# Decoder trunk on eight cores: modulation, first norm, gate and step projections in one stage, and the short convolution's two half-chains interleaved

## Time and profile before

| | us |
|---|---|
| time before, median of 2 | 5215.85 (5182.04 and 5249.67) |
| the profiled execution's own time | 5032.46 |
| its span (slowest core 7; cores 4998.8 to 5030.9) | 5030.9 |
| modulation, to the start of the norm | 124 |
| norm of 32 tiles | 142 |
| step and gate projections | 129 |
| stage "x", first 42 us: load of the first weights, projection of the first two channel tiles | PE busy 30.62, DVE 16.70, granted clock 0.81 |
| stage "x", last 62 us | PE busy 27.55, DVE 49.97, granted clock 0.76 |
| projections of q, k and v, 400 us | PE busy 399.58, granted clock 0.99 |
| first TensorE work of all | begins at 36.25 |
| all 12 blocks of the modulation, DMA in their 124 us | 240 GB/s |

### The profile page before, as it was taken

How to read it: one execution, slowest core, us unless ns; L and a number is a source line. 1 busy time by engine, 2 the same in 40 slices (tenths; PEclk the granted TensorE clock), 3 DMA queues, 4 the chain that set the end, 5 groups by cost and what they waited for, 6 DMA issues and landing times.

```text
span 5030.9 us, 58932 instructions; the slowest of 8 cores (4998.8 to 5030.9 us)
## 1 busy us (share of the span) xinstructions
PE 3773.8 (75%) x19886; PEld 1905.4 (38%) x19886; DVE 1929.6 (38%) x2197; ACT 1569.7 (31%) x2659; POOL 718.4 (14%) x494
## 2 busy tenths in 40 slices
PE   6297778699854454437888869799964798548998
PEld 2143444344312222223444434455542343214556
DVE  0305777421177777724555521122212000242222
ACT  0534555211212222213444420223203332223433
POOL 0500000000023333300000003211103000251111
PEclk9598888899856666665555569899986899779999
DMA  7623333343432222155131355611154201745111
GB/s 238 166 118 76 59 58 86 86 110 106 119 106 60 60 60 60 44 128 169 60 115 58 91 101 153 136 59 55 55 182 132 43 26 44 162 129 122 56 43 47
DMA packets 386993, 475.09 MB, mean 94 GB/s; under 512 B 235216, under 2 KB 293520, under 8 KB 377488
## 3 DMA queue, kind: packets, MB, share of 16 engines
q1 hardware_dynamic: 313664, 360.60, 23.3%
q0 software_dynamic: 60560, 85.56, 9.7%
q10 hardware_dynamic: 12480, 25.17, 1.5%
HBM read 399.74 MB, written 139.80 MB: 107 GB/s over the span
## 4 chain that ended last, share of the span: by engine, by line
PE 65%; DVE 11%; DMA 7%; issue 7%; ACT 6%; POOL 2%; SPq 1%; DVEq 0%; ACTq 0%; POOLq 0%
PE pf2a_u L856 7%; PE pff_u L1244 6%; PE pff_u L1227 6%; PE pff_u L1232 6%; PE p_s_u L1048 5%; PE pfc_u L1133 4%; PE pf2d_u L895 4%; PE modps_u L1183 3%; PE pf_u L1095 3%; PE p_o_u L1077 2%; PE pf2b_u L841 2%; PE pf2d_u L916 2%; PE pf2d_u L907 2%; DVE Mt_u L1743 2%; PE p_o_u L1073 1%
## 5 line engine op out<-in xcount | busy, mean ns | idle before, releaser
L856 PE MATMUL pf2a_u<-hT_u,Wc_u 128*128 128x512 bf16 x1536 | 362.1, 400 | 15.4 <-DMA Wc_u<-hy_w_in 15.2
L1851 DVE TENSOR_TENSOR Pbl_u<-Ptl_u,Ep_u 128x512 bf16<-128x512 f32 x384 | 264.6, 692 | 273.3 <-ACT Ptl_u L1447 263.3
L1227 PE MATMUL pff_u<-hTf_u,Wg_u 128*128 128x384 bf16 (+1 forms) x2112 | 360.9, 314 | 7.6 <-ACT sgl_u L1615 4.5
L1668 DVE SCALAR_TENSOR_TENSOR acc_u<-raw_u,cw_u,acc_u 128x2048 f32<-128x2048 f32 x144 | 338.6, 2351 | 15.3 <-DVE acc_u L1668 0.5
L1447 ACT ACTIVATE Ptl_u<-p_s_u 128x512 f32<-128x512 f32 (+1 forms) x400 | 232.5, 585 | 354.9 <-PE p_s_u L1048 312.6
L1048 PE MATMUL p_s_u<-Qp_u,Kp_u 64*128 64x128 bf16 (+4 forms) x1520 | 327.2, 339 | 19.4 <-DMA Qp_u<-Qd 19.4
L1244 PE MATMUL pff_u<-Wd_u,hid_u 128*128 128x512 bf16 x1452 | 319.8, 379 | 0.0
L2003 DVE TENSOR_TENSOR hid_u<-sgl_u,pff_u 128x384 bf16<-128x384 f32 (+1 forms) x264 | 136.8, 520 | 447.0 <-PE pff_u L1232 348.7
L2065 POOL TENSOR_TENSOR Dm_u<-tri_u,dtAall_u 128x512 f32<-128x512 f32 x136 | 184.9, 1366 | 758.5 <-PE p_seg_u L943 527.6
L943 PE MATMUL p_seg_u<-Dm_u,ustr_u 128*128 128x512 f32 x272 | 220.2, 915 | 93.9 <-ACT Lt_u L1373 83.9
L1232 PE MATMUL pff_u<-hTf_u,Wub_u 128*128 128x384 bf16 (+1 forms) x1536 | 260.5, 313 | 0.0
(11 more groups left out here) (246 smaller groups left out, 5541.7 us busy)
## 6 DMA issues: line engine op xcount, KB each, us to landing
xt_u<-xe SPq DMA_DIRECT2D x49, 512.0 KB, 6.5
adaw_u<-ada_w SPq DMA_DIRECT2D x12, 2048.0 KB, 10.6
adaw_u<-ada_w ACTq DMA_DIRECT2D x12, 2048.0 KB, 10.4
XSB<-stg_u SPq DMA_DIRECT2D x80, 256.0 KB, 3.1
xsb_u<-XSB SPq DMA_DIRECT2D x32, 640.0 KB, 6.8
ZS<-zst_u SPq DMA_DIRECT2D x17, 1024.0 KB, 3.9
ztl_u<-ZS SPq DMA_DIRECT2D x17, 1024.0 KB, 10.0
X<-xn_u POOLq DMA_DIRECT2D x33, 512.0 KB, 5.6
```

The lines of the kernel that those rows point to most:

```text
L856: mm = pe.matmul(xb.pf[n % 5], xb.W[cbk % 2][:, k, ci * 128:(ci + 1) * 128], hT[:, k, tt * 512:(tt + 1) * 512], start=(k == 0), stop=(k == 7))
L1227: mm = pe.matmul(pg[:, 0:N], f.Wg[:, k, ft * 128:(ft + 1) * 128], f.hT[:, k, 0:N], start=(k == 0), stop=(k == 7))
L1668: dve.scalar_tensor_tensor(a, rw[:, kk + o:kk + o + 2048], xb.cw[:, ct * 4 + kk:ct * 4 + kk + 1], a, ALU.mult, ALU.add).then_inc(*C.up("xa ...
L1851: m = dve.tensor_tensor(Pb.rearrange("p (b i) -> p b i", b=2), Pt.rearrange("p (b i) -> p b i", b=2), grow(E[g], 1, [128, 2, 256]), ALU.mult)
```

```diff
--- before.py
+++ after.py
...
+        fr_order = list(range(OT0, 32)) + list(range(OT0))
         with ExitStack() as es:
+            fr = NS()
+            fr.Wz = sb(es, "Wz", [128, 8, 2048], BF16)
...
+            fr.wa = sbs(es, "adaw", 3, [128, 8, 256], F32)
+            fr.bt = sbs(es, "adab", 3, [128, 256], F32)
+            fr.gt = sb(es, "ngt", [128, 2, D], F32)
+            fr.xt = sbs(es, "xt", 4, [128, D], F32)
+            fr.hb = sbs(es, "n0hb", 4, [128, D], BF16)
+            fr.ss = sb(es, "n0ss", [128, 32, 4], F32)
+            fr.zst = sbs(es, "zst", 4, [128, 512], F32)
+            fr.dtb_b = sb(es, "dtb_b", [128, 32], F32)
+            fr.A_b = sb(es, "A_b", [128, 32], F32)
+            fr.pm = pss(es, "modps", 2, [128, 512], F32)
+            fr.pt = pss(es, "n0pt", 2, [128, 1024], BF16)
+            fr.pd = pss(es, "dtps", 2, [128, 512], F32)
+            fr.pz = pss(es, "zps", 2, [128, 512], F32)
...
+        x_tts = [list(range(8)) if ct < 20 else list(range(3, 8)) for ct in range(24)]
+        x_n = {}
+        for ct in range(24):
+            for tt in x_tts[ct]:
+                x_n[(ct, tt)] = len(x_n)
+        x_turn = [{1: 0, 3: 1, 5: 2, 7: 3} if ct < 20 else {4: 0, 5: 1, 6: 2, 7: 3} for ct in range(24)]
+
+        def x_span(ct, hv):
+            return (1536, 512) if ct >= 20 and hv == 0 else (hv * 2048, 2048)
...
+            def mod_load(c):
+                if c >= 3:
+                    sp.wait_ge(*C.at("modmm", 0, c - 3))
+                    sp.wait_ge(*C.at("modev", 0, c - 3))
+                sp.dma_start(out=fr.wa[c % 3], in_=wview(ada_w[0])[:, :, c * 256:(c + 1) * 256]).then_inc(*C.dma("d_am%d" % (c % 3), 0, c))
+                sp.dma_start(out=fr.bt[c % 3], in_=row(ada_b, 256, c * 256)).then_inc(*C.dma("d_am%d" % (c % 3), 0, c))
+
+            def norm_load(i):
+                if i >= 4:
+                    sp.wait_ge(*C.at("hb", "n0", i - 4))
+                t = fr_order[i]
+                sp.dma_start(out=fr.xt[i % 4], in_=xe[t * 128:(t + 1) * 128, :]).then_inc(*C.dma("d_xt%d" % (i % 4), i))
+
+            for c in range(8):
+                mod_load(c)
+                if c == 2:
+                    sp.dma_start(out=fr.gt[:, 0, :], in_=row(nmg, D)).then_inc(*C.dma("d_modv", 0))
+                    sp.dma_start(out=fr.gt[:, 1, :], in_=row(nfg, D)).then_inc(*C.dma("d_modv", 0))
+                    sp.dma_start(out=fr.dtb_b, in_=row(dtb, 32)).then_inc(*C.dma("d_dtc"))
+                    sp.dma_start(out=fr.A_b, in_=row(alog, 32)).then_inc(*C.dma("d_dtc"))
+            for i in range(4):
+                norm_load(i)
+            for i in range(32):
+                if i + 4 < 32:
+                    norm_load(i + 4)
+                if 2 <= i < 2 + NOT:
+                    j = i - 2
+                    for c4 in range(4):
+                        sp.wait_ge(*C.at("zev", j, c4))
+                        sp.dma_start(out=ZS[j * 128:(j + 1) * 128, c4 * 512:(c4 + 1) * 512], in_=fr.zst[c4]).then_inc(*C.dma("d_zs%d" % c4, j))
+                if 14 <= i < 17:
+                    mod_load(i - 6)
+                elif i >= 19:
+                    mod_load(i - 8)
...
+            def mod_product(c):
+                pe.wait_ge(*C.at("d_am%d" % (c % 3), 0, c))
+                if c >= 2:
+                    pe.wait_ge(*C.at("modev", 0, c - 2))
+                for k in range(8):
+                    mm = pe.matmul(fr.pm[c % 2][:, 0:256], csb[:, k, :], fr.wa[c % 3][:, k, :], start=(k == 0), stop=(k == 7))
+                mm.then_inc(*C.up("modmm", 0, c))
...
+            def steps(i):
+                t = fr_order[i]
+                pe.wait_ge(*C.at("hTn", "n0", i))
+                for k in range(8):
+                    mm = pe.matmul(fr.pd[t // 16][:, t % 16 * 32:(t % 16 + 1) * 32], hT[:, k, t * 128:(t + 1) * 128], fr.Wdt[:, k, :],
+                                   start=(k == 0), stop=(k == 7))
+                return mm
+
+            def gate(i):
+                t = fr_order[i]
+                for c4 in range(4):
+                    n = i * 4 + c4
+                    if n >= 2:
+                        pe.wait_ge(*C.at("zev", (n - 2) // 4, (n - 2) % 4))
                     for k in range(8):
+                        mm = pe.matmul(fr.pz[n % 2], hT[:, k, t * 128:(t + 1) * 128], fr.Wz[:, k, c4 * 512:(c4 + 1) * 512],
                                        start=(k == 0), stop=(k == 7))
+                    mm.then_inc(*C.up("zmm", i, c4))
+
+            for c in range(8):
+                mod_product(c)
+            turn(0)
+            turn(1)
+            pe.wait_ge(*C.at("d_Wz"))
+            for i in range(32):
+                mm = steps(i)
+                if i == 31:
+                    mm.then_inc(*C.up("dtmm"))
+                if i < NOT:
+                    gate(i)
+                else:
+                    mod_product(i - 9)
+                if i + 2 < 32:
+                    turn(i + 2)
+            mod_product(23)
...
+            def x_turned(ct, tb):
+                i = ct * 4 + tb
+                if tb % 2 == 0:
+                    pe.wait_ge(*C.at("xc", ct, tb // 2))
+                if i >= 2:
+                    pe.wait_ge(*C.at("stg", (i - 2) // 4, (i - 2) % 4))
+                for j in range(8):
+                    b = tb * 8 + j
+                    tr = pe.transpose(xb.pt[tb % 2][:, j * 128:(j + 1) * 128], xb.xc[ct % 2][:, b * 128:(b + 1) * 128], identb)
+                tr.then_inc(*C.up("xtr", ct, tb))
+
+            for ct in range(24):
                 cbk, ci = divmod(ct, 4)
                 if ci == 0:
                     pe.wait_ge(*C.at("d_Wc%d" % (cbk % 2), cbk))
+                for tt in x_tts[ct]:
+                    n = x_n[(ct, tt)]
                     if n >= 5:
                         pe.wait_ge(*C.at("xev", n - 5))
                     for k in range(8):
                         mm = pe.matmul(xb.pf[n % 5], xb.W[cbk % 2][:, k, ci * 128:(ci + 1) * 128], hT[:, k, tt * 512:(tt + 1) * 512],
                                        start=(k == 0), stop=(k == 7))
                     mm.then_inc(*C.up("xmm", n))
+                    if 0 <= ct - 2 < 20 and tt in x_turn[ct]:
+                        x_turned(ct - 2, x_turn[ct][tt])
...
+            def square(i):
+                act.wait_ge(*C.at("d_xt%d" % (i % 4), i))
+                if i == 0:
+                    act.wait_ge(*C.at("ssz", "n0"))
+                if i >= 4:
+                    act.wait_ge(*C.at("ntr", "n0", i - 4))
+                act.activation(fr.hb[i % 4], fr.xt[i % 4], AF.Square, accum_out=fr.ss[:, i, 0:1]).then_inc(*C.up("sq", "n0", i))
+
+            def rstd(i):
+                act.wait_ge(*C.at("sv", "n0", i))
+                act.activation(fr.ss[:, i:i + 2, 2], fr.ss[:, i:i + 2, 1], AF.Ln).then_inc(*C.up("lnv", "n0", i))
+                act.wait_ge(*C.at("lnv", "n0", i))
+                act.activation(fr.ss[:, i:i + 2, 3], fr.ss[:, i:i + 2, 2], AF.Exp, scale=-0.5).then_inc(*C.up("rstd", "n0", i))
+
+            def gate_silu(j):
+                for c4 in range(4):
+                    act.wait_ge(*C.at("zmm", j, c4))
+                    if j >= 1:
+                        act.wait_ge(*C.at("d_zs%d" % c4, j - 1))
+                    act.activation(fr.zst[c4], fr.pz[(j * 4 + c4) % 2], AF.Silu).then_inc(*C.up("zev", j, c4))
+
+            for i in (0, 2):
+                square(i)
+                square(i + 1)
+                rstd(i)
+            for i in range(0, 32, 2):
+                if i + 4 < 32:
+                    square(i + 4)
+                    square(i + 5)
+                    rstd(i + 4)
+                for j in (i, i + 1):
+                    if j < NOT:
+                        gate_silu(j)
...
+            def x_silu(ct, hv):
+                o, w = x_span(ct, hv)
+                if hv == 0 and ct >= 18:
+                    act.wait_ge(*C.at("d_bc%d" % (ct % 2), ct - 2))
+                if hv == 0 and 2 <= ct < 22:
+                    act.wait_ge(*C.at("xtr", ct - 2, 3))
+                act.wait_ge(*C.at("xa", ct, hv, 3))
+                act.activation(xb.xc[ct % 2][:, o:o + w], xb.acc[hv][:, 0:w], AF.Silu).then_inc(*C.up("xc", ct, hv))
+
+            act.wait_ge(*C.at("rawz"))
+            for ct in range(24):
                 if ct >= 2:
                     act.wait_ge(*C.at("xa", ct - 2, 1, 3))
+                for tt in x_tts[ct]:
+                    n = x_n[(ct, tt)]
                     act.wait_ge(*C.at("xmm", n))
                     dst = xb.raw[ct % 2][:, 3 + tt * 512:3 + (tt + 1) * 512]
                     if tt < 4:
                         act.activation(dst, xb.pf[n % 5], AF.Identity, scale=flag).then_inc(*C.up("xev", n))
                     else:
                         act.copy(dst, xb.pf[n % 5]).then_inc(*C.up("xev", n))
+                    if 0 <= ct - 2 < 20 and tt in x_turn[ct]:
+                        tb = x_turn[ct][tt]
+                        if tb == 0 and ct >= 4:
```

(148 more changed lines are left out.)

110 lines of the change are left out of this document (8 added, 102 removed).

## The result

| | before | after |
|---|---|---|
| median, us | 5105.12 (10 runs, 5029.07 to 5416.11) | 4957.57 (11 runs, 4865.54 to 5168.71) |
| ratio | | 0.969 (95% interval 0.9653 to 0.9728) |
| profiled execution, us | 5032.46 | 4871.49 |
| span of core 7, us | 5030.9 | 4869.9 |
| first weights of stage x are asked for, median of the 8 cores | 401.3 | 379.8 |

The medians contain executions in which one die ran at a lower clock, and so was the one traced for the kernel with stage x put back (clock 0.773 to 0.783); the ratios compare undisturbed ones alone, so the ratio, and not the difference of the medians, is the size of the effect: 3.1%, 156 us of about 5035. In the spans of core 7 it is 161 us.

What follows compares the result with a forecast made beforehand. It took loads and gate rounds to bound the front, and TensorE's 400 us stage x. Saving 60 us in the front and 108 in stage x gave 5216 - 168 = 5048 us, 8 times in 10 between 4980 and 5115.

Steps and rivals of the forecast that it cites:

- the sum: Whole kernel: 60 us saved in the front and 108 us in stage x, 168 us together, 5216 - 168 = 5048 us.
- The prediction's stage x, 440 us: Stage x, interleaved: near the larger of VectorE's and TensorE's work, 440 us instead of 548, saving 108 us.
- VectorE's 378 us against TensorE's 400: Stage x: each engine's own work, VectorE's 403 us or 378 with C cut, TensorE's 400; the larger sets the time.
- 400 and 40: Stage x: TensorE's 400 us, plus 10 for the first weights, 15 of filling and 15 of tail.
- The prediction's front, 335 us: Merged modulation, norm, steps and gate: start, 17 rounds, 15 rounds and step arithmetic take 335 us instead of 395, saving 60.
- The start, forecast at 75 us: Front, before the first gate product: a third of the modulation, gate weights and first tiles, 18 MB at 240 GB/s.
- The 17 rounds with a gate: Front: steps, gate and transposition, about 9 us each, 153 in all: 7.3 us of product, one transposition and a stall.
- The stall: Front, gate rounds: two PSUM banks do not cover ScalarE's statistics and change of function; part of the 9 us.
- The 15 rounds with a modulation block: Front, last rounds: 6.5 us each, 98 us in all, set by the loads.
- the step arithmetic: Front: 8 us of step arithmetic on top of the start and the rounds.
- the later stages: Stages behind stage x: forecast not to change, so they add nothing to the saving.
- The rival named in the prediction: Front at 0.50 clock loses 80 us, tile stays 22 us, only C's cut gains 25: about 5270 us; no separate chance.

## Why the sum was right, two of its terms wrong, and the time outside the range

**The cause of the outcome is stage x, and in it mainly the order of TensorE's and ScalarE's work.** Of the 161 us by which core 7's span fell, 138 lie in stage x, 14 in the front, the merged stage ahead of it (by the medians of the eight cores 141 and 21.5), and 9 in later stages, where nothing was changed and the cause stays open. With stage x put back and the merged front kept, the kernel took 0.9979 of the time before; with both it takes 0.969. So the convolution stage gives 2.9 of the 3.1%.

Before, a channel tile was a ring of waits. The chain that ended last, kernel before (start us, us):

```profile
570.71 1.92 ACT xc_u L1302
...
575.47 1.92 PE ptb_u L869 x16
577.39 14.39 PE pf2a_u L856 x64
...
592.35 1.92 ACT xc_u L1302
...
597.10 1.93 PE ptb_u L869 x16
599.03 15.51 PE pf2a_u L856 x64
...
615.10 1.92 ACT xc_u L1302
```

The 64 products of the next tile (14.4 to 15.5 us), the SiLU behind its last eviction, staging and transpositions, and only then the following products: 22.2 us a tile. VectorE, whose own work is 17.2 us, was held by the same ring, as its timeline before shows (in brackets the idle time and what ended it):

```profile
572.73 1.35 DVE L1664 TENSOR_SCALAR acc_u<-raw_u,cw_u,cbv_u 128x2048 f32<-128x2048 f32 x1 [5.43 <-ACT xc_u L1302]
...
594.37 1.35 DVE L1664 TENSOR_SCALAR acc_u<-raw_u,cw_u,cbv_u 128x2048 f32<-128x2048 f32 x1 [4.30 <-ACT xc_u L1302]
```

After the change a tile takes 16.48 us and VectorE has no gap between its steps. The parts of the 141 us, each undone by itself in the kernel after: computing C everywhere again cost 20 us; running VectorE's two chains one after the other again cost 14 us in the stage; that leaves about 107 us for the order of TensorE and ScalarE. Half of the order does not do it: in the kernel before, moving ScalarE's first SiLU ahead of the last three evictions gave only 40 us, since TensorE still stood still for the stagings (59.0 us). That the rest of the new order, TensorE's interleaving above all, gives the remainder is what is left over; it was not run by itself, and these parts were never undone in pairs.

**The prediction's stage x, 440 us, was 32 too long.** It had the mechanism (waits for SiLU and staging go, the stage comes down to the fullest engine) and took the wrong engine. It weighed VectorE's 378 us against TensorE's 400, and took the larger. But the 400 were read from products at a granted clock of 0.88, with pauses at each tile that the change removes. Without them the clock was 0.98 and TensorE's work 327.7 + 49.1 = 377 us, level with VectorE's own 375.2. VectorE set the pace: in the steady part it was busy for 299.97 of 306 us and TensorE for 287.32, and with VectorE's two chains run one after the other, 0.77 us more a tile, the stage took 14 us more. The stage took 408.4 us on core 7: 375 and 33 for the first weights, filling and tail, where the forecast had 400 and 40.

**The prediction's front, 335 us, was 47 too short.** It forecast 60 us saved; 14 came on core 7. By its own terms:

- The start, forecast at 75 us: the first gate product began at 100. The forecast was 18 MB at 240 GB/s. The 8 modulation blocks and the gate's weights kept the DMA engines busy until 82 us, 16.9 MB at 206 GB/s on the mean, and one term was not in the sum: the chain from the last block to the first gate product, 18 us, in which the DMA share is 0.31. Timeline of the kernel after (the first gate products last):

```profile
81.94 3.69 PE L869 MATMUL modps_u<-adaw_u,csb_u 128*128 128x256 f32 x16 [1.81 <-DMA adab_u<-ada_b]
...
86.27 1.23 DVE L1743 SCALAR_TENSOR_TENSOR mod_u<-mod_u,ngt_u 128x1024 f32<-128x1024 f32 x1
...
89.83 2.48 DVE L1732 SCALAR_TENSOR_TENSOR xt_u<-xt_u,n0ss_u,mod_u 128x1024 f32<-128x1024 f32 x2 [1.99 <-ACT n0ss_u L1335]
...
91.27 5.54 POOL L2172 TENSOR_TENSOR n0hb_u<-xt_u,mod_u 128x1024 bf16<-128x1024 f32 x2 [57.52 <-DVE xt_u L1732]
...
96.92 0.77 PEld L877 LDWEIGHTS n0pt_u<-identb_u,n0hb_u 128*128 128x128 bf16 x8 [1.53 <-issue]
...
100.04 5.07 PE L895 MATMUL zps_u<-Wz_u,hT_u 128*128 128x512 bf16 x16
```

  The wait up to 82 us was one on bytes, not on the small bias rows that land last: with the rows of blocks 3 to 23 left out, the first gate product came only 2 us earlier, and the front was 13 us shorter, about what their 2.7 MB take at 210 GB/s.
- The 17 rounds with a gate, forecast at 9 us each: 10.3 each, 175 us. The stall was foreseen and priced too low. ScalarE does two squares, two function changes and the exponentials in one piece, and TensorE's two banks are full long before:

```profile
214.94 1.28 ACT L1333 ACT_TABLE_LOAD   x1 [0.35 <-DVE n0ss_u L1728]
216.24 0.21 ACT L1333 ACTIVATE n0ss_u<-n0ss_u 128x2 f32<-128x2 f32 x1
...
216.76 1.28 ACT L1342 ACT_TABLE_LOAD   x1
...
218.06 1.08 ACT L1342 ACTIVATE zst_u<-zps_u 128x512 f32<-128x512 f32 x2
...
218.80 5.30 PE L895 MATMUL zps_u<-Wz_u,hT_u 128*128 128x512 bf16 x16 [2.92 <-ACT zst_u L1342]
```

  TensorE waits 2.92 us here, and 33.1 us in nine waits. The two longest, 8.20 and 6.18 us, begin elsewhere: ScalarE itself had waited 5.16 and 3.15 us for the load of a tile. The first of these:

```profile
238.59 1.06 ACT L1329 ACTIVATE n0hb_u<-xt_u 128x1024 bf16<-128x1024 f32 x1 [5.16 <-DMA xt_u<-xe]
```

  Behind three of the six waits of 2.92 us a part of the next products ran at half clock: 16 of them took 5.30 us, against 3.61 behind the other three. Behind the two longest they took 6.49 and 6.27. In all, the 544 gate products took 133.6 us where the separate stage had needed 117.6. With a third bank for the gate (and one for the modulation blocks instead of two) the waits fell to 16.9 us, the products to 126.6, and the front by 22 us.
- The 15 rounds with a modulation block (98 us forecast, 100 measured) and the step arithmetic (8 and 7) held.

**The sum was right because the misses cancelled, which was luck, and the time was outside the range because of the level it was put on.** Stage x gave 30 us more than forecast and the front 46 less; the later stages, forecast to stay as they were, gave 9. So the forecast saving was 168 us and core 7's span fell by 161; the ratio says 156 us. The step that failed is the starting level. The forecast put its saving on the 5215.85 us of two executions, and both were among the four longest of ten; the ten executions of the same kernel have a median of 5105.12. The profiled execution, 5032.46 us, had shown that the kernel could be 3.5% under that median, and the range of plus or minus 1.3% left no room for it. 5105 less 168 is 4937 us, beside the measured 4957.57; 5032 less 168 is 4864 us, beside the 4871.49 of the profiled execution after.

The rival named in the prediction, a front at half clock and ScalarE's queue holding a tile at 22 us, did not come: the clock was 0.97 and 0.82 in the gate rounds and 0.93 in the last 15, and a tile took 16.48 us.

## What to carry to other kernels

Where two engines hand a tile back and forth in order, look in the chain of waits for a ring with the same few links in every tile; here its length, 22.2 us, and not any engine's load, was the price of a tile, and changing one engine's order alone gave 40 of about 107 us. Then compare the engines' loads, and allow for TensorE's work becoming shorter where its pauses go (here 400 us at a clock of 0.88 became 377 at 0.98). The merged stage had a new start of its own (first loads, then 18 us for the whole chain of one tile with little else at work), and an engine that batches side work between evictions needs banks that cover its longest piece. When two timed executions and the profiled one differ by more than the range you mean to give, widen the range.

## What the runs showed of the hardware

- On VectorE a step that reads what the step just before it wrote started 2.45 us behind it (three such take 7.26 us, each 2.35 long); a step of the other chain started 2.27 us behind it (588.14 to 590.41). Behind the shorter first step it was 1.44 against 1.26 us (586.70 to 588.14, 573.93 to 575.19). With the chains alternating, two of a tile's eight steps depend on the one just before instead of six: 0.77 us a tile, 4.5%. The Trainium skill, VectorE: DVE Perf Modes, section "Rules for kernel authors", says that chained steps drain in any case and that their number is what counts; in this case the order of dependent steps counted too, and the measurement decides.
- A change of ScalarE's function table cost 1.28 us, and the next activation began at once (at 216.24 us, behind a load from 214.94). The next load began at once too (at 216.76, behind an activation from 216.54 of about 0.2 us). The Trainium skill, ScalarE: Activation LUTs, section "What ACT_TABLE_LOAD costs", gives the same 1283 ns and 1.38 us of draining on top; that second part is not seen here.
- In the kernel after, on all eight cores, 42 pauses of TensorE of 2.92 to 2.94 us stood ahead of 16 gate products. Behind 29 of them the products took 5.2 to 5.3 us, a part of them at 1.2 GHz, and behind 13 they took 3.61, all at 2.4 GHz. With three banks the same rounds had pauses of 1.20 or 1.21 us, 46 of them ahead of 8 products, and all 46 times these took 1.89 us, at 2.4 GHz. In stage x after the change TensorE's waits were 0.7 us at most over 572 to 671 us, and the clock was 1.00.
